# Dividing the choice of experts of pairs 1 to 3 into fifteen parts behind the dots of the preceding pair

**Trace summary.** The page is one execution under the profiler, slowest core; times in us unless marked ns, Lnnn a source line. Parts: engine busy times, 40 slices in busy tenths (PEclk is TensorE's granted clock), DMA queues, the critical chain, the costliest instruction groups (busy, mean ns, idle before and its releaser), DMA issues. The chain is left out here.

```text
span 710.0 us, 10618 instructions; the slowest of 8 cores (693.3 to 710.0 us)
## 1 busy us (share of the span) xinstructions
PE 512.6 (72%) x4278; PEld 350.5 (49%) x4278; DVE 350.1 (49%) x787; ACT 162.5 (23%) x291; POOL 260.7 (37%) x219
## 2 busy tenths in 40 slices
PE   4898689897989989898999999961360507434535
PEld 1385577785768777686887874641110101001001
DVE  3773666447652566526433311254772847343431
ACT  3356310252122511335323133120101000000000
POOL 1423830104310341106333021037273637768830
PEclk9997899899997999889999999995685657766576
DMA  8517640119011270115730309979599779999992
GB/s 259 191 60 230 198 139 3 60 62 312 15 54 66 69 259 2 61 60 173 257 121 2 119 0 364 296 238 370 170 355 316 209 269 278 330 334 315 334 337 99
DMA packets 31729, 131.06 MB, mean 185 GB/s; under 512 B 4512, under 2 KB 5152, under 8 KB 27968
## 3 DMA queue, kind: packets, MB, share of 16 engines
q0 software_dynamic: 18432, 67.12, 28.2%
q1 hardware_dynamic: 13248, 63.25, 26.8%
HBM read 130.04 MB, written 0.31 MB: 184 GB/s over the span
## 5 line engine op out<-in xcount | busy, mean ns | idle before, releaser
L97 POOL TENSOR_TENSOR w_lo<-late,w_hi 128x1024 fp32r<-128x1024 f32 x24 | 60.7, 2531 | 109.4 <-ACT w_hi L91 109.4
L1504 PE MATMUL ps<-out_w,pf_spread 128*64 128x512 f32 x160 | 54.1, 817 | 64.7 <-DVE pf_spread L1690 35.3
L53 PE MATMUL ps<-h_lo,w_hi 128*128 128x512 f32 x192 | 90.4, 471 | 6.8 <-issue 4.3
L1679 DVE SCALAR_TENSOR_TENSOR pf_product<-query_w,pf_h_rows 128x1024 f32<-128x1024 f32 x57 | 68.9, 1236 | 44.4 <-DMA query_w<-in_down,pf_index 32.6
L1431 POOL DMA_INDIRECT query_w<-in_down,pf_index x57 | 59.7, 1048 | 82.7 <-DVE pf_product L1679 37.1
L55 PE MATMUL ps<-h_hi,w_hi 128*128 128x512 f32 x192 | 77.9, 406 | 0.0
L54 PE MATMUL ps<-h_hi,w_lo 128*128 128x512 f32 x192 | 77.8, 405 | 0.0
L1504 PE MATMUL ps<-pf_up_rest,pf_spread 128*64 128x512 f32 x96 | 30.5, 771 | 51.3 <-DVE pf_spread L1690 27.1
L1504 PEld LDWEIGHTS ps<-out_w,pf_spread 128*64 128x64 f32 x160 | 13.2, 182 | 103.8 <-issue 47.8
L53 PEld LDWEIGHTS ps<-h_lo,w_hi 128*128 128x128 f32 x192 | 38.0, 198 | 22.0 <-issue 14.6
L1436 POOL DMA_INDIRECT out_w<-in_up,pf_index x40 | 42.8, 1070 | 15.0 <-issue 10.5
(11 more groups left out here) (262 smaller groups left out, 974.7 us busy)
## 6 DMA issues: line engine op xcount, KB each, us to landing
late<-in_w_small SPq DMA_DIRECT2D x18, 1024.0 KB, 4.9
late<-in_w_kv SPq DMA_DIRECT2D x24, 512.0 KB, 8.5
late<-in_w_proj SPq DMA_DIRECT2D x3, 2048.0 KB, 9.7
mb_squares<-rows_dram SPq DMA_DIRECT2D x8, 512.0 KB, 8.0
out_w<-in_w_out SPq DMA_DIRECT2D x2, 2048.0 KB, 10.3
query_w<-in_w_query SPq DMA_DIRECT2D x2, 2048.0 KB, 21.1
late<-in_w_query SPq DMA_DIRECT2D x2, 2048.0 KB, 16.3
mb_x<-in_xT SPq DMA_DIRECT2D x4, 512.0 KB, 6.4
```

The lines of the kernel that those rows point to most:

```text
L53: pe.matmul(out, w_hi, x_lo, start=first, stop=False)
L97: pool.tensor_tensor(self.part(self.lo, m), self.part(self.raw, m), self.part(self.hi, m).bitcast(F32), ALU.subtract).then_inc(self.lo_mad ...
L1504: ins = pe.matmul(ps[halves[half], bank, part], x, weights[:, columns[half]][:, part], start=first, stop=last)
L1679: dve.scalar_tensor_tensor(out=product[:, n % 2, :], in0=down_slot(n), scalar=1.0, in1=h_rows[:], op0=ALU.mult, op1=ALU.mult, accum_out=do ...
```

**Old kernel.**

| what | value |
|---|---|
| time, median of 3 runs | 716.89 us (714.38 to 722.35) |
| span of the profiled execution, slowest core | 710.0 us |
| spans of the eight cores | 693.3 to 710.0 us |
| busy share PE / DVE / ACT / POOL | 72% / 49% / 23% / 37% |
| first gather issued | 471.56 us |
| last gather issued; its chain goes on with a DMA of 23.78 us | 670.22 us |
| end of that DMA | 694.0 us |
| gathers, queue q0 | 67.12 MB in 18432 packets |

**Task.**

```
q = (x @ w_query).reshape(tokens, 8 heads, 256)
s1, s2 = scores of the halves of q against 128 keys each
v1, i1 = top_k(s1, 16);  v2, i2 = top_k(s2, 16)
cand = v1[:, None] + v2[None, :]                # 256 sums
top_s, pos = top_k(cand, 16)
expert_idx = (i1 * 128 + i2) at pos
gate = softmax(top_s)
act = gelu(x . expert_down[expert_idx])         # 16 rows of 1024 for each head
out = sum over heads and k of gate * act * expert_up[expert_idx]
```

**Modification.** The generator `choose` yields after each of its parts; one part is run behind each dot, starting with dot 0 for pair 1, dot 16 for pair 2, dot 32 for pair 3. `rows` yields three times in each of its two calls. ScalarE's exponentials and copies of scores are placed to match. The operations and their number are the same; `choose(0)` runs whole, as before.

```diff
-    CHOOSE_AT = {1: G, 2: 4 * G, 3: 6 * G}
...
-            exps(1)
-            scores(2)
             for g in range(SLOTS // G):
-                if g == CHOOSE_AT[2] // G - 1:
-                    exps(2)
-                    scores(3)
-                if g == CHOOSE_AT[3] // G - 1:
-                    exps(3)
+                if g % (TOP // G) == 2 and g // (TOP // G) + 1 < PAIRS:
+                    exps(g // (TOP // G) + 1)
+                if g % (TOP // G) == 2 and g // (TOP // G) + 2 < PAIRS:
+                    scores(g // (TOP // G) + 2)
...
                     dve.tensor_copy(pos_f[:, :, eight], pos_part[:, :, eight]).then_inc(done, 1)
+                    yield
                     own(f"pos_f{n}")
...
                 dve.max_index(pos[:, first], top[:, first], few).then_inc(done, 1)
-                rows(1, first, EIGHT)
+                yield
+                yield from rows(1, first, EIGHT)
+                yield
...
                 dve.tensor_tensor(e[:], top[:], top[:, 0:1].to_broadcast([P, TOP]), ALU.subtract).then_inc(done, 1)
-                rows(2, second, TOP)
+                yield
+                yield from rows(2, second, TOP)
...
-            choose(0)
+            for _ in choose(0):
+                pass
...
+            choice = iter(())
             for n in range(SLOTS):
-                for p in range(1, PAIRS):
-                    if n == CHOOSE_AT[p]:
-                        choose(p)
+                if n % TOP == 0 and n // TOP + 1 < PAIRS:
+                    choice = choose(n // TOP + 1)
                 dot(n)
+                next(choice, None)
                 if n % G == G - 1 and n >= G:
                     weigh(n // G - 1)
```

**Predicted.** The prediction took the transfer of expert rows as the bound, with 20 us of holes in it, 15 to 16 us of them gained and the tail unchanged: 716.9 - 15.4 = 701.5 us, range 694 to 711.

**Outcome.** Run time went down by 1.1%.

| | kernel before | kernel after |
|---|---|---|
| time, median of 14 runs each | 720.63 us (714.38 to 727.7) | 714.19 us (704.82 to 720.95) |
| ratio after / before | | 0.9891, interval 0.9852 to 0.9931 |
| span of the profiled execution, slowest core | 710.0 us (core 5) | 713.9 us (core 2) |

The kernel is faster by 1.1%, some 7.9 us, where 15.4 us were forecast. Runs in which one half of the chip's cores ran over 1% longer at a lower clock, or that were over 1.5% above the fastest of their kernel (as the profiled execution after, whose span therefore isn't compared and which is read on core 5), count in the medians of this table but not in the ratios or in the means over many runs. A run's time is some 1.8 us above the span of its slowest core (715.72 against 713.9 us in the profiled execution after).

A forecast was written before the change was run, and what follows sets the result against it.

The forecast's parts named there:

- the retrieval is bound by transfers: Gathers of expert rows: all DMA engines busy at 325 GB/s, about 52 us of transfers for 16 slots.
- the holes came from a whole choice between two dots: GpSimd's down gathers wait for a dot while VectorE works through a choice; three stretches lose 20 us of transfers.
- the indices would be ready in time: Pair p's indices are made after dots 16p - 11 and 16p - 3, needed after dots 16p - 9 and 16p - 1.
- VectorE would keep up: Sixteen dots, a choice and the weighing take VectorE 49.6 us, just under 52 us of transfers, with little slack.
- The waits inside the choices: VectorE's stalls during a choice: pair 2's choice was taken at 27.1 us, with one stall of 6.48 us in it.
- the holes of the core that the page shows: Three 20 us stretches with DMA shares 0.55, 0.71 and 0.74: 20 us without transfers, 15 to 16 taken as gained.
- The reserve: The part of the 20 us not taken as gained, for stalls with the queue full and cores competing for memory.

**Why the prediction was wrong.**

Measured: a ratio of 0.9891 (0.9852 to 0.9931), 720.63 to 714.19 us in the medians. Forecast: 716.9 - 15.4 = 701.5 us, range 694 to 711.

**The main cause.** The time of the program is that of the slowest of eight cores. In the kernel before, VectorE of cores 5 and 7 is held up inside the choices, the stretches in which it picks the experts of a pair (27 us and 24 us for the choice of pair 2, against 13 us on core 0), and the transfers of these two cores have large holes; cores 4 and 6 have small ones, cores 0 to 3 none. Dividing the choices took 14.6 and 14.3 us off the spans of cores 5 and 7 (715.9 to 701.3 and 716.8 to 702.5 us, means over 31 runs before and 18 after), and 2.3 us off the other six on average. Those six then set the end. In the runs before, the latest of the six had ended at 713.5 us in the mean, so without cores 5 and 7 the slowest core would have gone from 719.3 to 713.5 us at best. It went to 710.1 us, 9.2 us less, as the six became shorter too (cores 4 and 6 most, by 2.9 and 4.2 us). Core 5 or 7 had been the slowest in 25 of 31 runs; afterwards in 1 of 18.

**What was right.** That the retrieval is bound by transfers: with 16 of 128 gathers left out, the time from the first gather to the end fell on every core, in the mean from 220.8 to 198.4 us. That the holes came from a whole choice between two dots and that its parts don't make them: with the choices whole at the new places the ratio was 0.997 (0.9928 to 1.0011) and the holes stayed (14.91 us of waiting at once on core 7), so the division did it and not the place. That the indices would be ready in time. That VectorE would keep up: in 124 of 128 stretches of 20 us, over all cores and two traces of the kernel after, the DMA engines were busy for at least 97% of the time, and with the choices of three pairs left out altogether the ratio was 0.9949 (0.9912 to 0.9986), no better than with them divided.

The size of the effect on the profiled core, about 15 us forecast and 14.6 us measured as a mean over many runs, is right in part by luck. The waits inside the choices were taken as given, but they vary. The time from first gather to end on core 5 fell by 19.9 us between the first traces of the two kernels (238.4 to 218.5 us, with no such waits after the change) and by 6.6 us between the second (230.8 to 224.2 us, with 19.6 us of them).

**The step that failed** is the one from that core to the program. The prediction summed the holes of the core that the page shows, 9.0 + 5.8 + 5.2 = 20 us, took 15.4 of them off the time, and left no term for the others. The list of cores stood beside it: in the same execution core 2 ended at 709.1 us, 0.9 us before core 5, and its choices made no hole. Its stage (the time from its first gather, at 486.9 us, to its end) took 222.2 us. Without its holes core 5, whose gathers start at 471.6 us, would end well before it. The right sum had been: the late starters, with 483 to 487 us plus about 220, end at 703 to 709 us whatever is done to the choices. In that single execution the gain was thus bounded at 0.9 us, had the other cores stayed as they were, and in a second trace of the kernel before at 3.9 us (719.1 us for core 5, 715.2 for core 1); over many runs, in which the starts of the cores vary, 9.2 us were gained.

**The reserve** was half wrong. The prediction kept back 4.6 of its 20 us for stalls and for cores competing for memory. The six cores without large holes had stages of 220.9 us before and 220.4 us after (means of twelve, from two traces each), so competition added nothing that shows. Stalls did cost something, in a place that the prediction doesn't name: VectorE's first weighing (gelu times gates) now comes before ScalarE has made the first gelu on some cores, and the gathers stood for 8.9 to 9.8 us in three of sixteen stages. In the kernel before, the choice of pair 1 had covered that wait. The Trainium skill's HBM Reference, section Specifications (TRN2), says that two cores share a domain's bandwidth, about 358 GB/s for each when both stream and about 425 for a core alone. The traces agree as to the steady part: 317 to 337 GB/s in fully busy stretches of core 5 after the change and of core 0 before it; single stretches of 20 us on cores 4 and 6 reached 359 to 369 GB/s.

**The kernel before itself** came out 3.7 us higher in the joint comparison (720.63 us) than in its first three runs (716.89). The ratio alone would have given 709.1 us from the first figure, inside the range, but the gain would still be half of the one forecast.

**What stays open** is what holds VectorE on cores 5 and 7. There the traces of the kernel before put every wait of over 2 us inside the choices of pairs 1 to 3 down to "issue" or to "remote" (another core or an unknown queue), up to 6.59 us at once, with no instruction of the kernel as the releaser, and show no such wait on cores 0 to 3. With whole choices all idle time inside the three of them added up to 30 to 36 us on cores 5 and 7 in all three traces; with divided ones to 0.1 us on both in one trace, and to 19.6 and 25.6 us in the other, while core 3 had 23.4 us in the first. So the division hides these waits and, as far as two traces can show it, also makes them rarer; why it would is as open as their cause.

**What to carry to other kernels.**

When the time is that of the slowest of several cores, look at all of them before summing: subtract the gain from the profiled core alone, and see which core ends last then. Its distance from the profiled one bounds the gain in that execution. A long piece of work on an engine that frees buffers should be divided so that each piece is short against what the queue holds: a piece of 13 us was hidden by nine down buffers at the old places but not behind the very first dot, one of 27 us was not hidden anywhere, and a divided one hid even 23.4 us of waits that come from no instruction of the kernel. Then look for what the long piece had covered: here the first gelu, which nobody had to wait for before.

**What the runs showed of the hardware that was not expected.**

The same program is not held up alike on all cores: in both traces of the kernel before, the stages of cores 5 and 7 were 230.8 to 238.4 us and those of the other six 216.0 to 226.0. VectorE stood idle inside the choices of three pairs for 31.1 to 36.1 us on cores 5 and 7, for 7.6 to 15.6 us on cores 4 and 6, and for at most 1.3 us on cores 0 to 3. An indirect gather's issue on GpSimd is not of fixed length: 0.94 us with few gathers outstanding, 0.94 to 1.98 us while all DMA engines are busy.
